# The chunked scan of an RWKV-7 layer on one Trainium2 core: two products on TensorE laced, keys of both chunks interleaved, one product moved from VectorE to GpSimd

## The chip, the cores and the metric

The kernel is one program on one core of a Trainium2 chip. The core has a TensorE (PE, matrix products), a VectorE (DVE), a ScalarE (ACT), a GpSimd (POOL), a SyncE (SP) that only issues transfers here, an on-chip SBUF and an accumulator memory PSUM of eight banks, into which TensorE writes. Each engine runs its own list of instructions in order; engines meet at semaphores. The metric is the device time of one execution of the whole program, in microseconds (us), as the median of several runs. Everything is in fp32, and each fp32 product on TensorE leaves two pairs of records in the trace, a weight load (PEld) and a matmul (PE): "x64" in a row of PE are 32 products.

## What is computed

The program is a network of two blocks. The change lies in one stage of the first block, a recurrence over 128-token tiles that holds, per head, a 64 x 64 state (16 heads, 64 channels each, width 1024):

```python
def wkv7_scan(s0, r, w, kk, a, k, v):
    def step(s, inp):
        r_t, w_t, kk_t, a_t, k_t, v_t = inp
        s_kk = jnp.einsum('bhvk,bhk->bhv', s, kk_t)
        s = (s * w_t[:, :, None, :] - s_kk[..., None] * (kk_t * a_t)[:, :, None, :]
             + v_t[..., None] * k_t[:, :, None, :])
        return s, jnp.einsum('bhvk,bhk->bhv', s, r_t)
...
    for d in range(2):
        yc, s_ctx = wkv7_scan(zero_state, *rwkv7_dir_inputs(cx, d, flip))
        yl, _ = wkv7_scan(s_ctx, *rwkv7_dir_inputs(lat, d, flip))
```

It runs in two directions d, each first over 256 context rows (`cx`) and then over 512 latent rows (`lat`); only the latent rows' outputs are used. `a` is a sigmoid of a low-rank product, `k` is multiplied by a factor that hangs on `a`, and `kk` is a normalised key.

## The kernel before

`stage_rwkv_scan` takes the recurrence in chunks of 64 rows. A tile n is 128 rows, one direction's, and holds two chunks, one in each half of the partitions; even n go forward, odd n backward. There are 12 tiles: n = 0 to 3 context, n = 4 to 11 latent. Inside a chunk the recurrence becomes the inverse of a unit triangular 64 x 64 matrix per head, built by doubling in six levels (1, 2, 4, ... 32), and between chunks a state is carried. `step` 0 and 1 of a tile are the first and the second chunk in time, and `rows_of` gives the half of the 128 rows that a chunk has.

What a level needs: VectorE transposes AT in blocks (L1112) and masks it with a constant into X (`level_mask`, L1120, two halves of eight heads, operands Y and a square of constants); TensorE multiplies X by AT (`level_change`, L834, one half after the other, for each head both chunks in turn, so that consecutive products lie on diagonal quarters of the 128 x 128 array); VectorE adds the result from PSUM to AT (`level_update`, L1129). Level 5 takes its transpose from PSUM and updates TT, the inverse.

TensorE's loop over n weaves three things, and fills with two of them the time in which it waits for the levels of the third:
- the tile n: score products, transposes, and the six levels;
- the tile n + 1: `prep_decay`, `prep_rate`, `prep_sums` (L862), the products that the decays and rates are made of;
- the tile n - 1: its outer chain. `b_times_v` (L878, B V into PSUM banks 2 and 3, rows of one chunk), `kappa_times_state` added to it, taken to SBUF by ScalarE as wb (`take_w`, L1049); `inverse_times` (L900: TT by wb, again into banks 2 and 3), taken by ScalarE as ub (`take_u`, L1055); `keys_to_state` (L915, tok_k by V) and, once ub is there, `betas_to_state` (L924, tok_b by ub), both summed in bank 4 + step, from which VectorE makes the new state (`new_state`, L1161 and L1164); and for latent tiles the outputs (`output_from_state`; `output_from_tile`, L950, which goes through all four quarters of the array in turn).

The order around the change is that of the loop's text. Between the levels stands, in the pass n:

```python
if nxt: prep_sums(n + 1)
if prev: b_times_v(n - 1, 1)
if now: level_change(n, 2)
if prev:
    inverse_times(n - 1, 0)
    keys_to_state(n - 1, 0)
    keys_to_state(n - 1, 1)
    betas_to_state(n - 1, 0)
if now: level_change(n, 3)
```

`b_times_v(n, 0)` comes at the end of the pass n, behind level 4. So B V and the inverse of a chunk are 16 heads each on one quarter of the array, one product after the other, and each half of the keys has two quarters.

On VectorE the same pass has, between `level_mask(n, 2)` and `level_update(n, 2)`, `prep_rates(n + 1)`: rate (L1139) and then the product of `tmp` by the key (L1140). `tmp` is the factor, written by ScalarE in eight instructions (`prep_factor`, L1033); `rate`, `tmp` and `ktil` are pieces of one array, and stand as x in the rows; `rkk` holds r, k and kk of the tile, 512 KB each, loaded by SyncE once the tile before has signalled `featured` and `keys_ready`. ScalarE goes on with the exponentials (L1041 to L1043) and signals `exped`; then GpSimd multiplies kappa by kk (L1082) and, after VectorE's `prep_beta` has signalled `featured`, ktil by tmp (L1085, then `keys_ready`). GpSimd's third work is TT = AT + I ahead of level 5 (L1091).

Of the kernel before, what the change touches and what calls it, by code (L numbers as in the profile page):

```python
# [659 lines left out]
def stage_rwkv_scan(k, y):  # L660

    nc, t = k.nc, k.t
    HP = D // P
# [5 lines left out]
    with ExitStack() as s:  # L669
# [66 lines left out]
        def chunk_of(n, step):  # L736
            return step if n % 2 == 0 else 1 - step
# [30 lines left out]
        with nc.Block() as block:  # L768
# [34 lines left out]
            def _(pe):  # L803
# [60 lines left out]
                                           start=True, stop=True)  # L864
                    mm.then_inc(sums_ps, 1)

                def b_times_v(n, step):
                    c = chunk_of(n, step)
                    r = rows_of(c)
                    if step == 0:  # L870
                        need(pe, bt_sb, n + 1)
                        need(pe, v_landed[n % 3], 16 * (n // 3 + 1))
                        need(pe, u_taken, 2 * n)
                    if step == 1:
                        need(pe, bt_sb, min(n + 2, TILES))
                    need(pe, gt_sb, outputs(min(n + step, TILES - 1)))
                    for h in range(2 * HP):
                        mm = pe.matmul(k.ps[r, 2 + h % 2, hcols(h)], BT[r, n % 2, slot(h), :],  # L878
                                       V[r, n % 3, h * C:(h + 1) * C], start=h < 2, stop=False)
                    mm.then_inc(bv_ps, 1)  # L880

                def kappa_times_state(n, step):
                    c = chunk_of(n, step)
# [5 lines left out]
                                       stop=h >= 2 * HP - 2)  # L889
                    mm.then_inc(w_ps, 1)  # L890

                def inverse_times(n, step):
                    r = rows_of(chunk_of(n, step))
                    need(pe, w_taken, 2 * n + step + 1)
                    if step == 0:
                        need(pe, updated, 2 * NL * (n + 1))
                        need(pe, bt_sb, min(n + 2, TILES))
                        need(pe, gt_sb, outputs(min(n + 1, TILES - 1)))
                    for h in range(2 * HP):
                        mm = pe.matmul(k.ps[r, 2 + h // 8, h % 8 * C:h % 8 * C + C], TT[r, slot(h), :],  # L900
                                       wb[r, h * C:(h + 1) * C], start=True, stop=True)
                    mm.then_inc(u_ps, 1)

                def keys_to_state(n, step):
                    if step == steps(n):
                        return
                    r = rows_of(chunk_of(n, step))
                    if n + 2 < TILES:
                        need(pe, exped, n + 3)
                    else:  # L910
                        need(pe, tok_taken, 2 * min(n + 2, TILES))
                        need(pe, state_new, states(n - 1))
                    for h in range(2 * HP):
                        cols = slice(h * C, (h + 1) * C)
                        pe.matmul(k.ps[half(h), 4 + step, hcols(h)], tok_k[r, n % 2, cols], V[r, n % 3, cols],  # L915
                                  start=h < 2, stop=False)

                def betas_to_state(n, step):
                    r = rows_of(chunk_of(n, step))
# [35 lines left out]
                for n in range(-1, TILES + 1):  # L955
                    now, nxt, prev = 0 <= n < TILES, n + 1 < TILES, n >= 1
                    if now:
                        need(pe, featured, n + 1)
                        need(pe, keys_ready, n + 1)
                        need(pe, w_taken, 2 * n - 1)  # L960
                        need(pe, u_taken, 2 * n - 2)
                        scores(beta, kappa[n % 3], 2, n).then_inc(at_ps, 1)
                        need(pe, y_added, outputs(n - 2))
                        turn(ktil, 6)
                        need(pe, state_new, states(n - 2))
                        turn(beta, 4)
                        need(pe, at_sb, 2 * n + 2)
                        scores(ktil, kappa[n % 3], 2, n).then_inc(bt_ps, 1)
                        if is_lat(n):
                            need(pe, tok_taken, 2 * n + 1)  # L970
                            scores(beta, rr[n % 3], 6, n).then_inc(qt_ps, 1)
                    if nxt:
                        prep_decay(n + 1)
                    if now:
                        level_change(n, 0)
                    if nxt:
                        prep_rate(n + 1)
                    if now:
                        if is_lat(n):
                            need(pe, bt_sb, n + 1)  # L980
                            scores(ktil, rr[n % 3], 2, n).then_inc(gt_ps, 1)
                        level_change(n, 1)
                    if nxt:
                        prep_sums(n + 1)
                    if prev:
                        b_times_v(n - 1, 1)
                    if now:
                        level_change(n, 2)
                    if prev:
                        inverse_times(n - 1, 0)  # L990
                        keys_to_state(n - 1, 0)
                        keys_to_state(n - 1, 1)
                        betas_to_state(n - 1, 0)
                    if now:
                        level_change(n, 3)
                    if prev:
                        kappa_times_state(n - 1, 1)
                        if is_lat(n - 1):
                            output_from_state(n - 1)
                        inverse_times(n - 1, 1)  # L1000
                    if now:
                        level_change(n, 4)
                    if prev:
                        betas_to_state(n - 1, 1)
                    if now:
                        b_times_v(n, 0)
                        last_turn(n)
                        kappa_times_state(n, 0)
                    if prev and is_lat(n - 1):
                        output_from_tile(n - 1)  # L1010
                    if now:
                        level_change(n, 5)
# [63 lines left out]
            def _(pool):  # L1076
                for n in range(-1, TILES):
                    now, nxt = n >= 0, n + 1 < TILES
                    if nxt:
                        need(pool, exped, n + 2)  # L1080
                        need(pool, rkk_landed, 48 * (n + 2))
                        pool.tensor_tensor(kappa[(n + 1) % 3][:, :, :], kappa[(n + 1) % 3][:, :, :], rkk[:, 2, :, :],  # L1082
                                           ALU.mult)
                        need(pool, featured, n + 2)
# [9 lines left out]
            def _(dve):  # L1094
# [40 lines left out]

                def prep_rates(n):
                    need(dve, rkk_landed, 48 * (n + 1))
                    need(dve, tmp_ready, n + 1)
                    dve.scalar_tensor_tensor(rate[:, :, :], rate[:, :, :], 1.0, rkk[:, 2, :, :], ALU.add, ALU.mult)  # L1139
                    dve.tensor_tensor(tmp[:, :, :], tmp[:, :, :], rkk[:, 1, :, :], ALU.mult)  # L1140
                    dve.drain()

                def prep_beta(n):
# [2363 lines left out]
```

## Time and profile before

| | us |
|---|---|
| median of 3 runs (lowest, highest) | 3768.14 (3761.12, 3775.26) |
| the profiled execution | 3768.12 |
| its span in the trace | 3766.3 |
| TensorE busy in the span | 3134.6 (83%) |
| VectorE busy | 1132.6 (30%) |
| ScalarE busy | 543.8 (14%) |
| GpSimd busy | 198.6 (5%) |

The profile is of one execution. Its shares are means over stages with different limits; the scan takes about 430 to 1000 us of the span, and only there do the changed lines run. A row of the order of time gives the start, the duration, and how many equal instructions follow without a break; matmuls overlap, so the distance between starts tells more than durations. In brackets stands the idle time ahead on that engine and what ended it.

### The profile page before, as it was taken

To read this page: it belongs to the slowest core of one execution; us is meant where nothing else is said; L and a number is where in the kernel's file an instruction comes from. 1 tells how busy PE (TensorE), PEld (TensorE's weight loads), DVE (VectorE), ACT (ScalarE), POOL (GpSimd) and SP (SyncE) were. 2 spreads that over 40 slices of the span, in tenths; PEclk is the share of its full clock that TensorE was granted. 3 is DMA by queue.
4 is the path that set the end of the run, shared out by engine and by line. 5 is a ranking of instruction groups with operands and counts; after the bars stand their busy time and mean duration, and the time that the engine had idled before them with its cause. 6 is when DMAs were issued, how large, how long until landed. Compare 5 with 4: busy or idle time off the path is not lost. (4 is left out here: it accounts for less than half of the span.)

```text
span 3766.3 us, 61862 instructions
## 1 busy us (share of the span) xinstructions
PE 3134.6 (83%) x27303; PEld 2145.5 (57%) x27303; DVE 1132.6 (30%) x1902; ACT 543.8 (14%) x995; POOL 198.6 (5%) x170
## 2 busy tenths in 40 slices
PE   3998489989888999985999999875977587887784
PEld 1454378888533444443999999862436254544442
DVE  0302477777542111345111111014013562111012
ACT  0001233333211000011000100101011141000000
POOL 0000012111100000000100000000000000100000
PEclk8999689999978999987999999887985698999997
DMA  8322312211304324614677777622100104899994
GB/s 350 120 70 77 92 50 55 68 51 27 141 13 119 102 75 152 250 38 152 202 273 276 238 268 279 239 87 97 67 1 0 62 0 201 350 426 427 427 427 154
DMA packets 246708, 612.13 MB, mean 163 GB/s; under 512 B 27188, under 2 KB 136278, under 8 KB 230968
## 3 DMA queue, kind: packets, MB, share of 16 engines
q1 hardware_dynamic: 217704, 522.93, 37.7%
q10 hardware_dynamic: 15968, 54.41, 3.8%
q0 software_dynamic: 12784, 30.99, 3.0%
q8 instruction: 212, 3.47, 0.4%
q14 instruction: 40, 0.33, 0.0%
HBM read 565.64 MB, written 42.63 MB: 162 GB/s over the span
## 5 line engine op out<-in xcount | busy, mean ns | idle before, releaser
L2648 PE MATMUL ps<-moe_xt,moe_wb 128*128 128x152 f32 (+1 forms) x3520 | 457.4, 292 | 2.3 <-DVE moe_xt L2810 2.3
L2648 PEld LDWEIGHTS ps<-moe_xt,moe_wb 128*128 128x128 f32 x3520 | 452.7, 194 | 2.9 <-issue 2.1
L1614 PE MATMUL ps<-ffn_h,ffn_wb 128*128 128x512 f32 x704 | 304.3, 595 | 15.5 <-PEq L1509 15.5
L2328 PE MATMUL ps<-hier_wb,hier_xt 128*64 128x256 f32 x2048 | 244.1, 394 | 73.4 <-DMA hier_wb<-in_expert_w_up 44.6
L2328 PEld LDWEIGHTS ps<-hier_wb,hier_xt 128*64 128x64 f32 x2048 | 160.5, 142 | 168.6 <-issue 62.0
L1614 PEld LDWEIGHTS ps<-ffn_h,ffn_wb 128*128 128x128 f32 x704 | 134.5, 191 | 185.4 <-issue 185.4
L2655 PE MATMUL ps<-moe_hT,moe_wb 128*128 128x152 f32 (+1 forms) x1760 | 227.2, 290 | 0.0
L2655 PEld LDWEIGHTS ps<-moe_hT,moe_wb 128*128 128x128 f32 x1760 | 222.7, 190 | 0.0
L834 PE MATMUL ps<-AT,X 64*64 64x64 f32 x4608 | 167.3, 229 | 35.3 <-DVE X L1120 18.9
L834 PEld LDWEIGHTS ps<-AT,X 64*64 64x64 f32 x4608 | 156.8, 143 | 47.0 <-issue 25.6
L1683 PE MATMUL ps<-ffn_g,ffn_wd 128*128 128x512 f32 x352 | 153.0, 598 | 2.6 <-PEq L1577 2.6
L2344 PE MATMUL ps<-hier_wb,hier_actT 128*64 128x512 f32 x512 | 118.3, 604 | 20.3 <-DMA hier_wb<-in_expert_w_down 14.5
L2931 PE MATMUL ps<-in_u,in_wb 128*128 128x512 f32 x256 | 112.8, 603 | 10.0 <-PEq L2858 10.0
L2814 DVE SCALAR_TENSOR_TENSOR moe_th<-moe_th,ps 128x152 f32<-128x152 f32 (+1 forms) x110 | 33.8, 307 | 286.1 <-ACT moe_th L2748 286.1
L1683 PEld LDWEIGHTS ps<-ffn_g,ffn_wd 128*128 128x128 f32 x352 | 67.4, 192 | 88.2 <-issue 88.2
L460 DVE SCALAR_TENSOR_TENSOR mix<-xx,vec,h 128x768 f32<-128x768 f32 (+1 forms) x48 | 43.6, 969 | 185.9 <-PE ps L528 152.7
L1642 DVE SCALAR_TENSOR_TENSOR ffn_th<-ffn_th,ps 128x512 f32<-128x512 f32 x22 | 15.1, 687 | 273.3 <-ACT ffn_th L1627 273.3
L2748 ACT ACTIVATE moe_th<-ps 128x152 f32<-128x152 f32 (+1 forms) x110 | 32.2, 293 | 421.2 <-PE ps L2648 421.2
L2931 PEld LDWEIGHTS ps<-in_u,in_wb 128*128 128x128 f32 x256 | 49.5, 194 | 73.2 <-issue 73.2
L1129 DVE TENSOR_TENSOR AT<-AT,ps 128x512 f32<-128x512 f32 x120 | 79.1, 684 | 32.6 <-PE ps L834 30.5
L2464 DVE COPY hier_xt<-ps 128x1024 f32<-128x1024 f32 x16 | 19.6, 1225 | 228.7 <-PE ps L2320 228.7
L2344 PEld LDWEIGHTS ps<-hier_wb,hier_actT 128*64 128x64 f32 x512 | 35.9, 138 | 80.0 <-issue 61.3
(487 smaller groups left out, 4061.8 us busy)
## 6 DMA issues: line engine op xcount, KB each, us to landing
moe_wb<-in_moe_w SPq DMA_DIRECT2D x60, 2048.0 KB, 10.4
hier_wb<-in_expert_w_gate SPq DMA_DIRECT2D x32, 2048.0 KB, 37.7
hier_wb<-in_expert_w_up SPq DMA_DIRECT2D x32, 2048.0 KB, 37.9
hier_wb<-in_expert_w_down SPq DMA_DIRECT2D x32, 2048.0 KB, 38.5
moe_wb<-in_moe_w SPq DMA_DIRECT2D x30, 1536.0 KB, 8.3
wb_ada<-in_ada_w SPq DMA_DIRECT2D x8, 3072.0 KB, 18.6
ada_late<-in_ada_w ACTq DMA_DIRECT2D x8, 3072.0 KB, 9.6
ffn_wb<-in_ffn_w SPq DMA_DIRECT2D x22, 1024.0 KB, 7.8
```

Of the source, the lines that this page charges most:

```text
L460: return dve.scalar_tensor_tensor(mix[:, n % 2, c, own], xx[:, c, own], k.v(f"mu{order[n]}")[:, c:c + 1], h[:, c, own], ALU.mult, ALU.add)
L834: mm = pe.matmul(k.ps[rows_of(c), g, q * C:(q + 1) * C], X[rows_of(c), at, :], AT[rows_of(c), at, :], start=True, stop=True)
L1129: dve.tensor_tensor(m, m, bank8(g), ALU.add).then_inc(updated, 1)
L1614: mm = pe.matmul(k.ps[:, bank + q, :], wb[:, j, q, c, o * P:(o + 1) * P], h[:, c, :], start=c == 0, stop=c == KC - 1)
L1683: mm = pe.matmul(k.ps[:, j, :], wd[:, j, c, :], g[:, c, :], start=c == 0, stop=c == FC - 1)
L2328: mm = pe.matmul(k.ps[both_halves(a), bank, 0:256], xs[:, c, :], wb[:, slot, at:at + 256], start=c == 0, stop=c == KC - 1)
L2344: mm = pe.matmul(k.ps[both_halves(a), 7, :], at_sb[:, c, :], wb[:, slot, at:at + 512], start=c == 0, stop=c == 3)
L2648: mm = pe.matmul(k.ps[:, bank, 0:width], wb[:, slot, at:at + P], xs[:, c, :], start=c == 0, stop=c == KC - 1)
L2655: mm = pe.matmul(out_columns(o, width), wb[:, slot, at:at + P], hT[:, f, 0:width], start=f == 0 and o % 3 == 0, stop=f == FC - 1 and (o % ...
L2748: return act.activation(th[:, slot, 0:width], k.ps[:, bank, 0:width], ACT.Tanh, scale=0.5)
L2814: dve.scalar_tensor_tensor(th[:, slot, 0:width], th[:, slot, 0:width], 1.0, k.ps[:, gate, 0:width], ALU.add, ALU.mult)
L2931: mm = pe.matmul(k.ps[:, e % 6, :], own[:, piece] if kind == "fm" else tokens[:, piece], tokens if kind == "fm" else own, start=c == 0, st ...
```

## The change

Three edits in `stage_rwkv_scan`.

1. On TensorE B V of the second chunk (`b_times_v(n - 1, 1)`) leaves its place ahead of level 2 and goes behind it, where its 16 products alternate, head by head, with the 16 of the first chunk's inverse (`inverse_and_second_b_times_v`). The two write different partitions of banks 2 and 3, and lie on diagonal quarters of the array. The waits of both come ahead of the first product.
2. `keys_to_state` goes through the heads once, and for each head does both chunks.
3. The product of the factor by the key, `tmp` by `rkk[:, 1]`, leaves VectorE (L1140) and goes to GpSimd, ahead of the kappa product, with waits for `tmp_ready` and for the loads, and a drain behind it. VectorE's rate gets a wait for `rate_tanh`.

```diff
@@ -864,20 +864,42 @@
                            start=True, stop=True)
     mm.then_inc(sums_ps, 1)
 
-def b_times_v(n, step):
-    c = chunk_of(n, step)
-    r = rows_of(c)
-    if step == 0:
-        need(pe, bt_sb, n + 1)
-        need(pe, v_landed[n % 3], 16 * (n // 3 + 1))
-        need(pe, u_taken, 2 * n)
-    if step == 1:
-        need(pe, bt_sb, min(n + 2, TILES))
-    need(pe, gt_sb, outputs(min(n + step, TILES - 1)))
+def one_b_times_v(n, step, h):
+    r = rows_of(chunk_of(n, step))
+    return pe.matmul(k.ps[r, 2 + h % 2, hcols(h)], BT[r, n % 2, slot(h), :],
+                     V[r, n % 3, h * C:(h + 1) * C], start=h < 2, stop=False)
+
+def one_inverse_times(n, step, h):
+    r = rows_of(chunk_of(n, step))
+    return pe.matmul(k.ps[r, 2 + h // 8, h % 8 * C:h % 8 * C + C], TT[r, slot(h), :],
+                     wb[r, h * C:(h + 1) * C], start=True, stop=True)
+
+def first_b_times_v(n):
+    need(pe, bt_sb, n + 1)
+    need(pe, v_landed[n % 3], 16 * (n // 3 + 1))
+    need(pe, u_taken, 2 * n)
+    need(pe, gt_sb, outputs(n))
     for h in range(2 * HP):
-        mm = pe.matmul(k.ps[r, 2 + h % 2, hcols(h)], BT[r, n % 2, slot(h), :],
-                       V[r, n % 3, h * C:(h + 1) * C], start=h < 2, stop=False)
+        mm = one_b_times_v(n, 0, h)
     mm.then_inc(bv_ps, 1)
+
+def inverse_and_second_b_times_v(n):
+    need(pe, w_taken, 2 * n + 1)
+    need(pe, updated, 2 * NL * (n + 1))
+    need(pe, bt_sb, min(n + 2, TILES))
+    need(pe, gt_sb, outputs(min(n + 1, TILES - 1)))
+    for h in range(2 * HP):
+        b = one_b_times_v(n, 1, h)
+        t_w = one_inverse_times(n, 0, h)
+        if h == 2 * HP - 1:
+            b.then_inc(bv_ps, 1)
+    t_w.then_inc(u_ps, 1)
+
+def second_inverse_times(n):
+    need(pe, w_taken, 2 * n + 2)
+    for h in range(2 * HP):
+        mm = one_inverse_times(n, 1, h)
+    mm.then_inc(u_ps, 1)
 
 def kappa_times_state(n, step):
     c = chunk_of(n, step)
@@ -889,31 +911,17 @@
                        stop=h >= 2 * HP - 2)
     mm.then_inc(w_ps, 1)
 
-def inverse_times(n, step):
-    r = rows_of(chunk_of(n, step))
-    need(pe, w_taken, 2 * n + step + 1)
-    if step == 0:
-        need(pe, updated, 2 * NL * (n + 1))
-        need(pe, bt_sb, min(n + 2, TILES))
-        need(pe, gt_sb, outputs(min(n + 1, TILES - 1)))
-    for h in range(2 * HP):
-        mm = pe.matmul(k.ps[r, 2 + h // 8, h % 8 * C:h % 8 * C + C], TT[r, slot(h), :],
-                       wb[r, h * C:(h + 1) * C], start=True, stop=True)
-    mm.then_inc(u_ps, 1)
-
-def keys_to_state(n, step):
-    if step == steps(n):
-        return
-    r = rows_of(chunk_of(n, step))
+def keys_to_state(n):
     if n + 2 < TILES:
         need(pe, exped, n + 3)
     else:
         need(pe, tok_taken, 2 * min(n + 2, TILES))
         need(pe, state_new, states(n - 1))
     for h in range(2 * HP):
-        cols = slice(h * C, (h + 1) * C)
-        pe.matmul(k.ps[half(h), 4 + step, hcols(h)], tok_k[r, n % 2, cols], V[r, n % 3, cols],
-                  start=h < 2, stop=False)
+        for step in range(steps(n)):
+            r, cols = rows_of(chunk_of(n, step)), slice(h * C, (h + 1) * C)
+            pe.matmul(k.ps[half(h), 4 + step, hcols(h)], tok_k[r, n % 2, cols], V[r, n % 3, cols],
+                      start=h < 2, stop=False)
 
 def betas_to_state(n, step):
     r = rows_of(chunk_of(n, step))
@@ -982,14 +990,11 @@
         level_change(n, 1)
     if nxt:
         prep_sums(n + 1)
-    if prev:
-        b_times_v(n - 1, 1)
     if now:
         level_change(n, 2)
     if prev:
-        inverse_times(n - 1, 0)
-        keys_to_state(n - 1, 0)
-        keys_to_state(n - 1, 1)
+        inverse_and_second_b_times_v(n - 1)
+        keys_to_state(n - 1)
         betas_to_state(n - 1, 0)
     if now:
         level_change(n, 3)
@@ -997,13 +1002,13 @@
         kappa_times_state(n - 1, 1)
         if is_lat(n - 1):
             output_from_state(n - 1)
-        inverse_times(n - 1, 1)
+        second_inverse_times(n - 1)
     if now:
         level_change(n, 4)
     if prev:
         betas_to_state(n - 1, 1)
     if now:
-        b_times_v(n, 0)
+        first_b_times_v(n)
         last_turn(n)
         kappa_times_state(n, 0)
     if prev and is_lat(n - 1):
@@ -1077,8 +1082,11 @@
 for n in range(-1, TILES):
     now, nxt = n >= 0, n + 1 < TILES
     if nxt:
+        need(pool, tmp_ready, n + 2)
+        need(pool, rkk_landed, 48 * (n + 2))
+        pool.tensor_tensor(tmp[:, :, :], tmp[:, :, :], rkk[:, 1, :, :], ALU.mult)
+        pool.drain()
         need(pool, exped, n + 2)
-        need(pool, rkk_landed, 48 * (n + 2))
         pool.tensor_tensor(kappa[(n + 1) % 3][:, :, :], kappa[(n + 1) % 3][:, :, :], rkk[:, 2, :, :],
                            ALU.mult)
         need(pool, featured, n + 2)
@@ -1135,9 +1143,9 @@
 
 def prep_rates(n):
     need(dve, rkk_landed, 48 * (n + 1))
+    need(dve, rate_tanh, n + 1)
     need(dve, tmp_ready, n + 1)
     dve.scalar_tensor_tensor(rate[:, :, :], rate[:, :, :], 1.0, rkk[:, 2, :, :], ALU.add, ALU.mult)
-    dve.tensor_tensor(tmp[:, :, :], tmp[:, :, :], rkk[:, 1, :, :], ALU.mult)
     dve.drain()
 
 def prep_beta(n):
```

TensorE's list between the sums and level 4 of a latent tile; B V is `V,BT`, the inverse `wb,TT`, the keys `V,tok_k`, the betas `ub,tok_b`. Before:

```order
L862 MATMUL ps<-sq,lw 128x128 x16
L878 MATMUL ps<-V,BT 64x64 x16
L834 MATMUL ps<-AT,X 64x64 x32
L900 MATMUL ps<-wb,TT 64x64 x16
L915 MATMUL ps<-V,tok_k 64x64 x32
L924 MATMUL ps<-ub,tok_b 64x64 x16
L834 MATMUL ps<-AT,X 64x64 x32
```

Changed, the start of the piece:

```order
L862 MATMUL ps<-sq,lw 128x128 x16
L834 MATMUL ps<-AT,X 64x64 x32
L869 MATMUL ps<-V,BT 64x64
L874 MATMUL ps<-wb,TT 64x64
L869 MATMUL ps<-V,BT 64x64
```

and its end, 32 products of the lace later:

```order
L869 MATMUL ps<-V,BT 64x64
L874 MATMUL ps<-wb,TT 64x64
L923 MATMUL ps<-V,tok_k 64x64 x32
L932 MATMUL ps<-ub,tok_b 64x64 x16
L834 MATMUL ps<-AT,X 64x64 x32
```

Level 2 now follows the sums directly, and B V stands between level 2 and the keys, one product of it ahead of each of the inverse.

VectorE's list in the same tile, with the semaphores that each waits for: level 1's update, level 2's transpose and mask, the rates, level 2's update. Before:

```order
L1129 TENSOR_TENSOR AT<-AT,ps 128x512 [waits change_ps] x2
L1112 STREAM_TRANSPOSE Y<-AT 128x512 [waits updated] x2
L1120 TENSOR_TENSOR X<-Y,sq 128x512 [waits flipped] x2
L1139 SCALAR_TENSOR_TENSOR x<-x,rkk 128x1024 [waits tmp_ready,rkk_landed]
L1140 TENSOR_TENSOR x<-x,rkk 128x1024
```

Changed:

```order
L1137 TENSOR_TENSOR AT<-AT,ps 128x512 [waits change_ps] x2
L1120 STREAM_TRANSPOSE Y<-AT 128x512 [waits updated] x2
L1128 TENSOR_TENSOR X<-Y,sq 128x512 [waits flipped] x2
L1148 SCALAR_TENSOR_TENSOR x<-x,rkk 128x1024 [waits tmp_ready,rate_tanh,rkk_landed]
L1137 TENSOR_TENSOR AT<-AT,ps 128x512 [waits change_ps] x2
```

The second instruction of the rates is gone, and the update follows the first.

GpSimd's list, one tile from the kappa product to the next tile's. Before:

```order
L1082 TENSOR_TENSOR kappa<-kappa,rkk 128x1024 [waits rkk_landed,exped]
L1085 TENSOR_TENSOR x<-x 128x1024 [waits featured]
L1091 TENSOR_TENSOR TT<-AT,sq 128x512 [waits updated,u_ps]
L1091 TENSOR_TENSOR TT<-AT,sq 128x512 [waits updated]
L1082 TENSOR_TENSOR kappa<-kappa,rkk 128x1024 [waits rkk_landed,exped]
```

Changed:

```order
L1087 TENSOR_TENSOR x<-x,rkk 128x1024 [waits rkk_landed,tmp_ready]
L1090 TENSOR_TENSOR kappa<-kappa,rkk 128x1024 [waits exped]
L1093 TENSOR_TENSOR x<-x 128x1024 [waits featured]
L1099 TENSOR_TENSOR TT<-AT,sq 128x512 [waits updated,u_ps]
L1099 TENSOR_TENSOR TT<-AT,sq 128x512 [waits updated]
```

The new product stands first, and no longer waits for the exponentials.

## Rows read from the trace of the kernel before

**Rows 1.** Stretches: length, busy PE, PEld, DVE, ACT, POOL; clock, DMA share, GB/s.

```profile
770.00:820.00 50.00, 45.60 (x1333) 43.16 (x1334) 38.00 (x60) 17.86 (x35) 7.65 (x4) 0.97 0.18 47
```

**Rows 2.** Groups of TensorE, 440 to 1000 us: busy time, mean ns; idle before.

```profile
L915 PE MATMUL ps<-V,tok_k 64*64 64x64 f32 x704 | 22.8, 220 | 0.0
...
L950 PE MATMUL ps<-GT,V 64*64 64x64 f32 x512 | 10.2, 220 | 2.1 <-ACT ub L1055 1.2 <-issue 0.9
```

**Rows 3.** TensorE in time, latent tile: start, duration, instruction, count [idle before].

```profile
767.51 2.08 PE L834 MATMUL ps<-AT,X 64*64 64x64 f32 x64 [0.40 <-DVE X L1120]
...
771.89 1.90 PE L878 MATMUL ps<-V,BT 64*64 64x64 f32 x29
773.58 0.27 PE L834 MATMUL ps<-AT,X 64*64 64x64 f32 x1
...
775.50 0.22 PE L900 MATMUL ps<-wb,TT 64*64 64x64 f32 x1
...
777.25 0.27 PE L915 MATMUL ps<-V,tok_k 64*64 64x64 f32 x1
...
778.84 0.27 PE L924 MATMUL ps<-ub,tok_b 64*64 64x64 f32 x2
...
779.71 0.27 PE L834 MATMUL ps<-AT,X 64*64 64x64 f32 x1
```

**Rows 4.** VectorE in time, the same tile.

```profile
772.19 1.25 DVE L1120 TENSOR_TENSOR X<-Y,sq 128x512 f32<-128x512 f32 x2
773.36 1.22 DVE L1139 SCALAR_TENSOR_TENSOR x<-x,rkk 128x1024 f32<-128x1024 f32 x1
774.49 1.22 DVE L1140 TENSOR_TENSOR x<-x,rkk 128x1024 f32<-128x1024 f32 x1
775.78 1.28 DVE L1129 TENSOR_TENSOR AT<-AT,ps 128x512 f32<-128x512 f32 x2
...
778.21 1.25 DVE L1120 TENSOR_TENSOR X<-Y,sq 128x512 f32<-128x512 f32 x2
```

**Rows 5.** ScalarE in time, the same tile.

```profile
768.34 3.19 ACT L1033 ACTIVATE x<-x,kar,kah 128x128 f32<-128x128 f32 x8
...
774.41 0.65 ACT L1043 ACTIVATE x<-ps 128x512 f32<-128x512 f32 x1
...
777.56 1.02 ACT L1055 ACTIVATE ub<-ps 64x1024 f32<-64x1024 f32 x1 [2.50 <-PE ps L900]
```

**Rows 6.** GpSimd in time, the same tile.

```profile
775.15 2.78 POOL L1082 TENSOR_TENSOR kappa<-kappa,rkk 128x1024 f32<-128x1024 f32 x1 [28.71 <-ACTq L1044]
```

**Rows 7.** Two lines of the code: ns lowest/median/highest, first and last start.

```profile
L1085 POOL TENSOR_TENSOR x<-x x12: 2337/2358/2368, 446.1 to 929.6; 128x1024 f32<-128x1024 f32 x12
...
L3372 DVE TENSOR_SCALAR at_pr<-at_pr,at_rz x32: 485/486/773, 2999.3 to 3091.0; 128x512 f32<-128x512 f32 x32
```

**Rows 8.** GpSimd and VectorE in time, a later stage, at the 773 ns.

```profile
3024.05 0.61 POOL L3301 COPY at_qz<-fm 64x512 f32 x1 [28.25 <-PE ps L3336]
...
3024.17 0.77 DVE L3372 TENSOR_SCALAR at_pr<-at_pr,at_rz 128x512 f32<-128x512 f32 x1
```

**Rows 9.** ScalarE, VectorE and TensorE in time, a context tile.

```profile
549.07 3.19 ACT L1033 ACTIVATE x<-x,kar,kah 128x128 f32<-128x128 f32 x8
...
552.20 1.25 DVE L1120 TENSOR_TENSOR X<-Y,sq 128x512 f32<-128x512 f32 x2
...
554.04 0.27 PE L834 MATMUL ps<-AT,X 64*64 64x64 f32 x1
```

**Rows 10.** TensorE in time, the first tile, level 3.

```profile
475.65 3.68 PE L834 MATMUL ps<-AT,X 64*64 64x64 f32 x64 [3.94 <-DVE X L1120]
```

**Rows 11.** TensorE in the last tile, level 2, and that stretch with its clock.

```profile
952.03 3.44 PE L834 MATMUL ps<-AT,X 64*64 64x64 f32 x64 [2.42 <-DVE X L1120]
...
952.00:955.00 3.00, 2.97 (x56) 2.97 (x58) 2.46 (x4) 0.00 (x0) 0.00 (x0) 0.50 0.00 0
```

## The prediction

> **What bounds the kernel now.** Only the scan changes, so only its stretch (about 440 to 1000 us) was read, first by busy time: in 50 us TensorE is busy for 45.6 and VectorE for 38 [rows 1]. Neither number says what a saving is worth, so the next views are the engines' orders of time in one latent tile, the one worked on from 755 to 801 us, around the place of the edit [rows 3 to 5]. See there which one ends last before each start. TensorE works without a gap: B V of the tile before (L878) at 771.89, the level 2 product (L834) at 773.58, the inverse products (L900) at 775.50, the keys (L915) at 777.25, the betas (L924) at 778.84, the level 3 product at 779.71 [rows 3]. The level 2 product needs the mask that VectorE starts at 772.19; two halves take 1.25 us [rows 4], so the first half is there about 0.7 us later (half of 1.25 and the handing over, an estimate), at 772.9. TensorE begins 0.68 us after that. B V, which fills 771.89 to 773.58, thus stands on the path for 0.68 us and covers a wait for VectorE for its other 1.0 us.
>
> **Lacing on TensorE.** A product leaves two records. Products on one quadrant follow each other at 53 ns a record (1.69 us for the 32 of B V); a level product, which alternates two diagonal quadrants, has 64 in 1.92 us, 30 ns each [rows 3]. The lace has the quadrants of the level product, so B V and inverse fall from 1.69 + 1.75 to 1.92 us. The keys get the four-quadrant order of the output from the tile (L950): 20 ns in place of 32 [rows 2], which takes their 1.59 us to 1.0.
>
> On the path stands something else. With B V gone, the level 2 product starts with its mask, at 772.9; the lace runs from 774.82 to 776.74; ScalarE starts copying 0.31 us after the last inverse product is issued and takes 1.02 [rows 3, 5]; with 0.05 for the handing over the betas start at 778.1, when the keys have been done for 0.4 us: their gain is hidden. 0.87 us of betas, and level 3 starts at 779.0. From level 2 to level 3 that is 6.09 us against 6.13 before, so a latent tile gains 0.68 + 0.04 = 0.72 and not the 2.1 us that TensorE saves. For a context tile the same reading gives 554.04 less 552.9, 1.1 us [rows 9]. With 7 latent tiles (0.7 to 0.8 each), 3 context tiles, about 0.1 lost in the last tile (its mask is late anyway) and 0.5 gained in the pass that ends the scan, this part alone is worth 9 us.
>
> **One product less on VectorE.** L1140 takes 1.22 us, and the level 2 update starts right behind it, at 775.78 [rows 4]. Without it the level 3 mask would start 1.2 us sooner than 778.21; but even from there its first half is ready at 778.9 and TensorE comes at 779.0. So I cost it at nothing in the tiles from 1 on, covered by the copy and the betas; only in tile 0, where TensorE waits 3.94 us for such a mask [rows 10], 1.2 us. Both edits alone: 10 us, 3758.
>
> **The same product on GpSimd.** It starts when the factor is written, 768.34 + 3.19 = 771.53 [rows 5], and takes 2.34 to 2.37 us as its like on GpSimd does [rows 7]: 771.6 to 774.0. VectorE's mask, which reads two SBUF operands, wants to start in the middle of it, at 772.19. Do they run beside each other? GpSimd's other product started at 775.15 and took 2.78 us in place of 2.36, while VectorE's L1140, also with two SBUF operands, ran on to 775.71: 0.42 more for 0.56 of overlap, and none of VectorE's work was longer [rows 4, 6, 7]. So one waits for the other. The updates and transposes behind it, with one SBUF operand, kept their length. For VectorE as the later one the trace has one near row: of 32 equal TENSOR_SCALARs one took 0.77 us instead of 0.49, and that one began 0.12 us into a GpSimd copy of 0.61 [rows 7, 8]. It finished as if it had been let in 0.2 us before the copy's end. No row shows a two-operand VectorE instruction beginning inside a GpSimd one, so the bounds are no wait at all and a wait to the end. I take the wait, less 0.2 us at most, since rows 8 are nearest.
>
> The Trainium skill (SBUF — State Buffer, "SBUF: two separate sides") says that a VectorE instruction with two SBUF inputs and a GpSimd instruction that reads SBUF exclude each other for a whole instruction, whichever starts first. By that rule too the mask waits for GpSimd's end; rows 6 and 8 agree as far as they go.
>
> Then the mask starts at 773.8 to 774.0, the level 2 product at 774.5 to 774.7 instead of 773.58, and with the 0.04 of the chain a latent tile loses 0.85 to 1.1: 1.0 x 7 = 7 us lost in place of 5 gained. Behind the masks VectorE's L1139 wants to start at 775.2, and GpSimd's kappa product, free to go at 775.06 + 0.1 [rows 5], wants the same moment; I let L1139 go first, since it is next in a queue already running, and kappa then ends at 778.7, before the level 3 mask. In a context tile the factor comes at 549.07 + 3.19 = 552.26, 0.06 after the first half-mask's start [rows 9], so GpSimd is the one that waits. Either VectorE keeps going (1.1 gained, of which kappa, late, can take all back at the level 3 mask) or GpSimd slips in before the second half (0.7 lost). I take nothing for these three and tile 0; the ends are 4.5 gained and 3.3 lost.
>
> **The clock.** TensorE would stand idle from 772.0 to 774.6 in each latent tile. After an idle 2.42 us before a level product, that product took 3.44 us, at a granted clock of 0.50, 1.2 GHz [rows 11], where one after 0.40 us of idle time took 2.08 [rows 3]: 1.4 us more. I take it for 4 of the 7 tiles, 6 us; the ends are none and all, 0 and 10.
>
> What I cost at nothing: the new wait on the tanh (older than the factor, which is waited for anyway); the wait for the factor on GpSimd, behind which stand kappa (needed only by the next tile) and the product with beta, ready 10 us later; B V's signal, now at 776.8, needed after the level 3 product; the loads, whose releaser (GpSimd's last product) moves with the rest. If that cover were gone, each would cost its own delay.
>
> Sum: 7 + 0 + 6 + 0.1 - 0.5 = 13 us more. The profiled execution took 3768.12 us (span 3766.3), the median of the runs shown is 3768.14; so 3781.
>
> **Rivals.** VectorE isn't held by GpSimd: the gains of the lace stay, 3758. For it: in rows 4 VectorE never lost; against it: rows 8. 20%.
>
> GpSimd gets its turn twice: it asks at 775.15, before L1139 has begun, and kappa's 2.3 us go in between. L1139 then ends at 778.7, the update follows, the level 3 mask starts at 781.2, its product at 781.9 instead of 780.7, and the new state behind the mask is late by the same again in part: 1.4 us more in a latent, 1.9 in a context tile, 3781 + 9.8 + 5.7 = 3797. It decides from 0.05 us of order between the two requests. For it: it may come first; against it: VectorE's instructions overlap by 0.08 us, and leave no hole. 20%.
>
> The lace doesn't overlap, because both its halves write the same two PSUM banks: 64 records at 53 ns, 3.4 us instead of 1.92, 1.5 x 11 = 16 us more, 3797. Against it: the level products also write one bank from two quadrants, at 30 ns [rows 3]. 5%. The Trainium skill (TensorEngine Tiling (Array Packing), "Gotcha 1: PSUM Pressure") says that different row tiles cannot access the same PSUM bank at once; the level product, whose two quadrants are different row tiles of one bank, speaks against it where the columns differ too.
>
> TensorE is the bound after all, and all it saves counts: (1.5 + 0.6) x 11 = 23 us, 3745. Against it: the wait for the mask and for the copy, above. 3%.
>
> **How the numbers follow.** The forecast, 3781, has 52%; by its own bounds (0.85 to 1.1 a tile, context 4.5 gained to 3.3 lost, clock 0 to 10) it lies between 3770 and 3789. The range reaches down to the first rival and up past the second, 3757 to 3803. 0.5% is 19 us (about what a measurement of this kernel can tell from no change), so the bounds are 3749 and 3787: faster 4% (the last rival and the low tail of the first), slower 35% (second and third rival, and the forecast's upper end), the rest within.
>
> **What would show it.** Right: in a latent tile a GpSimd product of 2.3 us beginning 0.1 us behind L1033, the level 2 mask longer or later than 1.25 us behind its transposes, and the level 2 product with idle time before it put down to that mask; the lace's 64 records in 1.9 us, the keys' in 1.0, and betas that wait for ub. Wrong: a mask of 1.25 us inside the GpSimd product (then 3758), a lace of over 3 us, or kappa ahead of L1139.

## The result and the profile after

The changed kernel takes 3778.14 us against 3769.33 us for the kernel before, medians of 16 runs each: a ratio of 1.0026, with a 95% interval of 1.0017 to 1.0035, so 9.8 us more (6.4 to 13.2); the two medians themselves differ by 8.8. The forecast was 3781, 13 us more. The profiled execution took 3775.8 us, with a span of 3774.0.

First the stretch of 50 us, as in [rows 1]: TensorE and VectorE are both less busy, and the mean clock is lower.

```profile
770.00:820.00 50.00, 42.94 (x1286) 40.50 (x1284) 35.74 (x54) 15.57 (x29) 10.57 (x5) 0.90 0.18 47
```

Then the order of time on TensorE in the latent tile that answers to [rows 3] (the sums L862, the level 2 and 3 products L834, the lace of L869 and L874, the keys L923, the betas L932):

```profile
771.50 2.08 PE L834 MATMUL ps<-AT,X 64*64 64x64 f32 x64 [0.40 <-DVE X L1128]
773.90 2.06 PE L862 MATMUL ps<-sq,lw 64*128 64x128 f32 x32 [0.32 <-DVE lw L1141]
778.59 3.41 PE L834 MATMUL ps<-AT,X 64*64 64x64 f32 x64 [2.64 <-DVE X L1128]
781.84 0.22 PE L874 MATMUL ps<-wb,TT 64*64 64x64 f32 x1
781.84 0.22 PE L869 MATMUL ps<-V,BT 64*64 64x64 f32 x1
...
783.59 0.27 PE L923 MATMUL ps<-V,tok_k 64*64 64x64 f32 x2
...
785.02 1.08 PE L932 MATMUL ps<-ub,tok_b 64*64 64x64 f32 x29 [0.22 <-ACT ub L1060]
785.89 0.27 PE L834 MATMUL ps<-AT,X 64*64 64x64 f32 x1
```

TensorE stands idle for 2.64 us until the mask (L1128) is there. Why the mask is late, VectorE shows (the answer to [rows 4]), and behind it ScalarE's factor (to [rows 5]) and GpSimd (to [rows 6]):

```profile
776.18 2.96 DVE L1128 TENSOR_TENSOR X<-Y,sq 128x512 f32<-128x512 f32 x2
779.06 1.21 DVE L1148 SCALAR_TENSOR_TENSOR x<-x,rkk 128x1024 f32<-128x1024 f32 x1
```

```profile
772.34 3.19 ACT L1038 ACTIVATE x<-x,kar,kah 128x128 f32<-128x128 f32 x8
```

```profile
775.63 2.35 POOL L1087 TENSOR_TENSOR x<-x,rkk 128x1024 f32<-128x1024 f32 x1 [24.60 <-ACTq L1040]
779.15 3.35 POOL L1090 TENSOR_TENSOR kappa<-kappa,rkk 128x1024 f32<-128x1024 f32 x1 [1.16 <-ACTq L1049]
```

GpSimd's product runs from 775.63 to 777.98. The two halves of the mask, 1.25 us in [rows 4], take 2.96; TensorE gets the first half at 778.59. GpSimd's kappa product in turn waits for VectorE's rate (L1148), 3.35 instead of 2.35 us. The level 2 product then runs for 3.41 us, where the level 1 product above it took 2.08, at a granted clock near 0.5, 1.2 GHz (columns as in [rows 1]):

```profile
778.00:781.00 3.00, 2.41 (x46) 2.41 (x47) 2.66 (x4) 1.05 (x3) 1.85 (x1) 0.52 0.02 5
```

In a context tile (to [rows 9]) VectorE had begun the first half when GpSimd asked. GpSimd got in between the two halves:

```profile
552.53 3.41 DVE L1128 TENSOR_TENSOR X<-Y,sq 128x512 f32<-128x512 f32 x2
555.87 1.21 DVE L1148 SCALAR_TENSOR_TENSOR x<-x,rkk 128x1024 f32<-128x1024 f32 x1
```

```profile
552.71 2.69 POOL L1087 TENSOR_TENSOR x<-x,rkk 128x1024 f32<-128x1024 f32 x1 [18.10 <-ACTq L1040]
555.85 3.45 POOL L1090 TENSOR_TENSOR x<-x,rkk 128x1024 f32<-128x1024 f32 x1 [0.46 <-ACTq L1049]
```

```profile
553.23 1.15 PE L834 MATMUL ps<-AT,X 64*64 64x64 f32 x32 [0.59 <-DVE X L1128]
556.00 1.78 PE L834 MATMUL ps<-AT,X 64*64 64x64 f32 x32 [1.61 <-DVE X L1128]
557.56 0.31 PE L869 MATMUL ps<-V,BT 64*64 64x64 f32 x1
```

L1090 is the kappa product. Here the second half of the level 2 product waits another 1.61 us, and the lace behind it runs at the lower level:

```profile
557.50:560.00 2.50, 2.50 (x58) 2.50 (x56) 2.50 (x5) 0.00 (x0) 1.80 (x1) 0.56 0.00 0
```

Over the whole scan, the masks' line of VectorE, before and after (groups: busy time, mean ns):

```profile
L1120 DVE TENSOR_TENSOR X<-Y,sq 128x512 f32<-128x512 f32 x120 | 75.0, 663 | 0.0
```

```profile
L1128 DVE TENSOR_TENSOR X<-Y,sq 128x512 f32<-128x512 f32 x120 | 95.7, 838 | 0.0
```

20.7 us more for the same 120 masks. For TensorE's level products, the idle time put down to the masks (before: 18.9 us in all):

```profile
L834 PE MATMUL ps<-AT,X 64*64 64x64 f32 x4608 | 170.1, 231 | 60.5 <-DVE X L1128 46.0 <-issue 14.5
```

### The profile page after: what moved, and what is told of

It reads as the page before. It is cut to its first block and busy times, and to the rows that moved or that the text cites. A ratio compares the mean times of both kernels' runs of the same rounds, so it can differ in the third digit from the quotient of the medians.

```text
span 3774.0 us, 61865 instructions
## 1 busy us (share of the span) xinstructions
PE 3110.3 (82%) x27303; PEld 2123.0 (56%) x27303; DVE 1142.3 (30%) x1890; ACT 544.5 (14%) x995; POOL 237.5 (6%) x182
## 5 line engine op out<-in xcount | busy, mean ns | idle before, releaser
L834 PE MATMUL ps<-AT,X 64*64 64x64 f32 x4608 | 170.1, 231 | 60.5 <-DVE X L1128 46.0
L834 PEld LDWEIGHTS ps<-AT,X 64*64 64x64 f32 x4608 | 158.8, 145 | 74.6 <-DVE X L1128 51.1
L2352 PE MATMUL ps<-hier_wb,hier_actT 128*64 128x512 f32 x512 | 118.5, 604 | 20.3 <-DMA hier_wb<-in_expert_w_down 13.5
L1128 DVE TENSOR_TENSOR X<-Y,sq 128x512 f32<-128x512 f32 x120 | 95.7, 838 | 0.0
```

Source lines behind the costliest of these rows:

```text
L834: mm = pe.matmul(k.ps[rows_of(c), g, q * C:(q + 1) * C], X[rows_of(c), at, :], AT[rows_of(c), at, :], start=True, stop=True)
L1128: dve.tensor_tensor(group(X, g), m, wide(f"c_off{LEVELS[l]}", 1 - n % 2), ALU.mult).then_inc(masked, 1)
L2352: mm = pe.matmul(k.ps[both_halves(a), 7, :], at_sb[:, c, :], wb[:, slot, at:at + 512], start=c == 0, stop=c == 3)
```

## The experiments

The kernels were judged by time against the kernel before on the same chip, and by two distances that can be read in every trace: from the start of the level 1 product to that of level 2, and from level 2 to level 3. Latent tiles are n = 4 to 10, context tiles n = 1 to 3; us.

| kernel | ratio to before (95%) | 1 to 2, latent | 2 to 3, latent | 1 to 2, context | 2 to 3, context |
|---|---|---|---|---|---|
| before | 1 | 6.07-6.19 | 6.01-6.13 | 5.68-5.80 | 6.01-6.13 |
| changed | 1.0026 (1.0017-1.0035) | 7.08-7.09 | 5.85-6.02, three at 7.30-7.40 | 4.66 | 7.80, 9.23, 9.35 |
| changed, product on VectorE | 0.9962 (0.9948-0.9975) | 5.38 | 6.02-6.03 | 4.66 | 6.02-6.03 |
| lace alone | 0.9957 (0.9940-0.9973) | 5.38-5.39 | 6.02-6.13 | 4.66 | 6.02-6.13 |
| keys alone | 0.9986 (0.9972-1.0000) | 6.07-6.19 | 5.81-5.92 | 5.68-5.80 | 5.81-5.92 |
| before, product on GpSimd | 1.0031 (1.0020-1.0043) | 7.08-7.09 | 6.01-6.13 | 5.68-5.80 | 8.10-8.21 |
| changed, GpSimd late | 0.9956 (0.9944-0.9969) | 5.38-5.39 | 5.85-5.97 | 4.66 | 5.85-5.97 |
| changed, GpSimd behind the mask | 0.9997 (0.9984-1.0010) | 5.38-5.39 | 7.01-7.04 | 4.66 | 7.01-7.02 |
| changed, filler on TensorE | 1.0035 (1.0023-1.0046) | 7.08-7.10 | 5.85-6.09 | 6.38 | 7.53 |
| changed, copy on GpSimd | one run | 5.75 | 5.85-6.02 | 4.66 | 6.37-6.48 |
| GpSimd late, lace first | 0.9952 (0.9938-0.9965); again 0.9944 (0.9928-0.9960) | 6.30 | 4.61-4.62 | 5.91 | 4.61-4.62 |
| GpSimd late, lace cut in two | 0.9951 (0.9935-0.9968) | 5.38 | 5.23-5.24 | 4.98 | 5.26-5.27 |

**The product back on VectorE**, with the waits that belong to it, all else as changed (the edit's main lines):

```diff
-pool.tensor_tensor(tmp[:, :, :], tmp[:, :, :], rkk[:, 1, :, :], ALU.mult)
+dve.tensor_tensor(tmp[:, :, :], tmp[:, :, :], rkk[:, 1, :, :], ALU.mult)
```

> The changed kernel with the product of factor and key back on VectorE; lace and interleaved keys stay. Theory 1 (GpSimd's product holds VectorE's level 2 mask, and the idle time that follows costs clock): 8 to 10 us less than the kernel before; from the level 1 product's start to the level 2 product's 5.3 to 5.5 us in latent tiles (before 6.07 to 6.19, changed 7.08), 4.66 in context tiles; no level 2 product at half clock. Rival A (B V was a needed cover, so the new order on TensorE is itself the loss): 5 to 9 us more than before, as the changed kernel.

14 us less than before (9 to 20), and the distance fell to 5.38: rival A is out. The new order on TensorE is a gain by itself.

**Only the product moved**, TensorE's order as before:

> The kernel before with nothing but the move of the product to GpSimd. Theory 1: level 2's mask is held in latent tiles until GpSimd ends, so the level 2 product starts 1.0 us later (level 1 to level 2 about 7.1 us); in context tiles the second half of the mask is held and level 2 to level 3 grows by 1 to 1.6 us; the idle time is about 1 us because B V covers the rest, so the clock stays high: 8 to 12 us more than before. Rival A: within 2 us of before, since TensorE's order is that of before.

11.7 us more (7.5 to 16). Level 1 to level 2 is 7.08 us with B V ahead of level 2 and 7.08 without it. That is why the parts don't add up: -14 and +11.7 should make -2, and the whole made +9.8. The lace gains by taking B V off the path ahead of level 2; a mask that comes after B V's end in either order leaves it nothing to gain there. In context tiles the price was above what was expected (8.1 to 8.2 against 7.0 to 7.7).

**GpSimd's product late**, behind kappa, the level 3 mask and the new state:

```diff
+pool.tensor_tensor(kappa[(n + 1) % 3][:, :, :], kappa[(n + 1) % 3][:, :, :], rkk[:, 2, :, :],
+                   ALU.mult)
...
+if now:
+    need(pool, masked, 2 * NL * n + 2 * 3 + 2)
+if n >= 1:
+    need(pool, state_new, states(n - 2) + 1)
 pool.tensor_tensor(tmp[:, :, :], tmp[:, :, :], rkk[:, 1, :, :], ALU.mult)
```

> The changed kernel, but GpSimd makes the kappa product first and the product of factor and key only after the level 3 mask and the new state of the tile before, where VectorE has no instruction with two SBUF operands for 2 us. Theory 1: as with the product on VectorE or a little better, 8 to 12 us less than before; mask pairs of 1.25 us again, level 1 to level 2 5.3 to 5.5 us in latent tiles. Rival B (it is not the moment but GpSimd's added 2.4 us a tile that costs, through the keys and the loads behind them): 5 to 9 us more than before, as the changed kernel.

16.6 us less (12 to 21): rival B is out, GpSimd's added time costs nothing that the times show where it meets no mask of level 2. GpSimd and VectorE in one latent tile of this run:

```profile
758.01 2.37 POOL L1087 TENSOR_TENSOR kappa<-kappa,rkk 128x1024 f32<-128x1024 f32 x1 [27.56 <-ACTq L1049]
763.67 2.37 POOL L1094 TENSOR_TENSOR x<-x,rkk 128x1024 f32<-128x1024 f32 x1 [3.28 <-DVE N L1176]
```

```profile
759.93 1.61 DVE L1132 TENSOR_TENSOR X<-Y,sq 128x512 f32<-128x512 f32 x2
...
763.41 1.28 DVE L1141 TENSOR_TENSOR AT<-AT,ps 128x512 f32<-128x512 f32 x2
764.61 1.30 DVE L1124 STREAM_TRANSPOSE Y<-AT 128x512 f32<-128x512 f32 x2
765.83 1.36 DVE L1132 TENSOR_TENSOR X<-Y,sq 128x512 f32<-128x512 f32 x2
```

Update (one operand in PSUM) and transpose (one operand) run beside the product at their usual 1.28 and 1.30; only the masks, with two SBUF operands, stretch: by 0.36 behind kappa, by 0.11 at the product's end.

**GpSimd's product behind the level 2 mask**:

```diff
+if now:
+    need(pool, masked, 2 * NL * n + 2 * 2 + 2)
 pool.tensor_tensor(tmp[:, :, :], tmp[:, :, :], rkk[:, 1, :, :], ALU.mult)
```

> The changed kernel, but GpSimd's product waits for VectorE's level 2 mask. Theory 1: the mask is not held (level 1 to level 2 5.4 us in latent and 4.66 in context tiles); VectorE's rate follows the mask at once, GpSimd waits for it and then runs beside update and transposes, but its kappa product comes 1.5 us later than in the changed kernel's place would allow and meets the level 3 mask: level 2 to level 3 6.0 to 7.2 us; 4 to 12 us less than before. If GpSimd gets in ahead of the rate, the rate, the update and the level 3 mask are late by 2 us: level 2 to level 3 7.5 to 8 us, and the time within 4 us of before. Rival B (GpSimd's added time costs wherever it stands): as the changed kernel, 8 to 12 us more than before.

Level 2's mask is free, and the hold has moved to level 3's, as theory 1 had it; the row of VectorE is a latent tile's:

```profile
771.75 3.39 DVE L1130 TENSOR_TENSOR X<-Y,sq 128x512 f32<-128x512 f32 x2
```

The distances are those expected. The time, 1 us less (6 less to 4 more), is above the 4 to 12 less expected: 7.0 is near the upper end of what was given for level 2 to level 3.

**Filler on TensorE** in the wait: `filler`, behind the level 1 update, makes 20 x 2 products of AT by AT into banks 0 and 1, where the level 2 product overwrites them:

```diff
 if now:
+    filler(n)
     level_change(n, 2)
```

> The changed kernel with 40 extra products on TensorE (AT by AT into the banks that the level 2 product then overwrites; their results are not used) between the sums and the level 2 product, where TensorE waits for the held mask; about 2.4 us, which end before the mask does. Clock part of theory 1 (idle time ahead of level 2 drops the granted clock, and the products behind it run at 1.2 GHz): level 2 to level 3 is 5.9 to 6.0 us in all latent tiles (changed kernel: 7.3 to 7.4 in three of seven) and about 7.6 in all context tiles (changed: 7.8 to 9.4), so 5 to 10 us less than the changed kernel, within 4 us of the kernel before. Rival D (the longer product comes from the hold itself, not from idle time): as the changed kernel, 8 to 12 us more than before.

The clock part holds in the latent tiles: TensorE's rows there,

```profile
779.72 2.55 PE L842 MATMUL ps<-AT 64*64 64x64 f32 x80
782.41 2.08 PE L834 MATMUL ps<-AT,X 64*64 64x64 f32 x64
```

show a level 2 product of 2.08 us although the mask was held as long (2.95 us), and all seven tiles are at 5.85 to 6.09. So it is idle time that made the longer products, and rival D is out. The other traces agree: with 0.62 to 1.30 us of idle time ahead of it (product on VectorE, only the product moved, GpSimd late, lace alone, GpSimd behind the mask, copy) none of 42 latent level 2 products was slow, and with 2.62 to 2.64 us three of seven were. The time did not follow: 13 us more than before. In the context tiles the filler itself took the place of the wait (6.38 + 7.53 against 4.66 + 9.23 in tile 2, and against 4.66 + 7.80 in tile 3, where the clock had not fallen). In four latent tiles (5, 6, 8 and 9) the way from level 4 to level 5 grew from 9.4 (11.5 in tile 5) to between 11.8 and 13.1 us; in tiles 6, 8 and 9 the last step of the pass shrank by 2.3 to 4.5, in tile 5 it did not. Part of TensorE's idle time of the kind "issue" had moved, from the level products (14.5 us in the changed kernel) to the output from the tile, which stands ahead of level 5:

```profile
L834 PE MATMUL ps<-AT,X 64*64 64x64 f32 x4608 | 162.8, 226 | 28.4 <-DVE X L1136 22.8 <-issue 5.5
...
L965 PE MATMUL ps<-QT,ub 64*64 64x64 f32 x512 | 11.7, 230 | 10.5 <-issue 10.5
```

In the one profiled execution the sum of the tiles 1 to 11 is 7.6 us less than in the changed kernel's, but the median of the runs isn't. That execution was the fastest of the twelve (3769.45 against a median of 3776.66), so its trace shows less time than the median run had; where the others lost theirs stays open.

**One operand on GpSimd**, a copy of the key in place of the product (the factor is left out of k):

```diff
-pool.tensor_tensor(tmp[:, :, :], tmp[:, :, :], rkk[:, 1, :, :], ALU.mult)
+pool.tensor_copy(tmp[:, :, :], rkk[:, 1, :, :])
```

> The changed kernel with GpSimd's product turned into a copy of the key at the same place (one SBUF operand in place of two; the factor is left out of k, so the values differ). By the copies of a later stage (0.61 us for half as many columns) it takes about 1.2 us. If any GpSimd instruction on SBUF holds a VectorE instruction with two SBUF operands: the first half of the level 2 mask in latent tiles ends when the copy ends, about 1.2 us after its own start instead of 0.67 (changed kernel 2.35). If only a GpSimd instruction with two SBUF operands does: all halves of the mask take 0.63 to 0.7 us there.

```profile
761.61 1.04 POOL L1087 COPY x<-rkk 128x1024 f32<-128x1024 f32 x1 [24.87 <-ACTq L1040]
```

```profile
762.18 1.62 DVE L1128 TENSOR_TENSOR X<-Y,sq 128x512 f32<-128x512 f32 x2
```

The pair takes 1.62 instead of 1.25. A copy holds the mask too, for as long as it runs: TensorE's distance is 5.75, between 5.38 (nothing there) and 7.08 (a product of 2.35).

**Lace alone** and **keys alone**:

```diff
-for h in range(2 * HP):
-    for step in range(steps(n)):
+for step in range(steps(n)):
+    for h in range(2 * HP):
```

> The lace alone: product on VectorE, and the keys of the two chunks one after the other as before. If the keys' gain is hidden behind the copy of ub: level 2 to level 3 stays at 6.0 us as in the run with lace and keys, and the time within 2 us of that run. If it is hidden only in part (keys of 1.75 us end 0.35 us after ub is there): 6.3 to 6.4 us, and 3 to 4 us more than that run, which is still 6 to 12 us less than before.

> The kernel before with nothing but the interleaved keys. The keys take 1.0 to 1.1 us in place of 1.75 to 1.86; the betas then wait for ub, which is there 0.2 us before the old start of the betas: level 2 to level 3 falls by 0.2 us at most, 0 to 2.5 us less than before. If the keys were on the path: 0.7 us a tile, 7 us less.

Without the interleaved keys level 2 to level 3 is 6.02 to 6.13, with them 6.02 to 6.03: hidden behind ub, as the prediction said, but for up to 0.1 in every other tile. Alone on the kernel before they bring 0.2 a tile, the wait for ub that was left. The time agrees (5 us less, 0 to 11), though it can't tell 2 from 7.

**Two orders that go further.** The lace ahead of level 2, where the wait for VectorE is, and the same lace cut in two, each with the late GpSimd product:

```diff
 if nxt:
     prep_sums(n + 1)
+if prev:
+    inverse_and_second_b_times_v(n - 1)
 if now:
     level_change(n, 2)
 if prev:
-    inverse_and_second_b_times_v(n - 1)
```

> As the run with the late GpSimd product, but the lace of B V and inverse stands ahead of the level 2 product, where B V alone stood before; behind level 2 come only keys and betas. Theory 1, with the wait for VectorE's level 2 mask as what bounds that place: the lace covers the wait (level 1 to level 2 6.1 to 6.3 us), the copy of ub is done long before the betas, and the level 3 product follows VectorE's own chain from mask to mask: level 2 to level 3 4.0 to 4.8 us in place of 6.0, so 12 to 20 us less than before. Rival C (level 3 hangs on something else than ub, such as the update of level 2 or the exponentials ahead of the keys): level 2 to level 3 stays at 5.5 us or more, and the time within 5 us of before.

> The version with the whole lace ahead of level 2 once more, beside the cut one on the same chip: 12 to 24 us less than the kernel before; level 1 to level 2 6.3 and level 2 to level 3 4.6 us in latent tiles.

> As the run with the lace ahead of level 2 and the late GpSimd product, but with the lace cut in two: eight heads ahead of the level 2 product and eight behind it. Half a lace (0.95 us) fits the wait for the mask: level 1 to level 2 5.4 us in latent tiles in place of 6.3; behind level 2, half a lace, the copy of ub and the betas: level 2 to level 3 5.0 to 5.2 us in place of 4.6. Sum 10.4 to 10.6 in place of 10.9, so 3 to 5 us less than the uncut version. If level 2 to level 3 comes out at 5.5 us or more, no gain over it.

With the lace first, ub is copied long before the betas, and the next wait is for VectorE's own chain, as the row of the level 3 product shows (the view ends at 768, inside that product):

```profile
765.42 1.15 PE L932 MATMUL ps<-ub,tok_b 64*64 64x64 f32 x32
767.29 0.92 PE L834 MATMUL ps<-AT,X 64*64 64x64 f32 x24 [0.72 <-DVE X L1133]
```

18 and 21 us less than before; rival C is out. From level 1 to level 3 a latent tile needs 12.2 us before, 11.4 with the product on VectorE, 10.9 with the lace first and 10.6 with the lace cut. The last 0.3 can't be seen in the times: the cut version was expected 3 to 5 us under the uncut, and beside it on the same chip it came out 2.6 above (0.9951 against 0.9944), with intervals that overlap.

## Why the prediction came out as it did

The direction and the mechanism were right, the sum nearly so, and in part by errors that met. From the first level product of tile 0 to the last of tile 11 the two traces differ by 11.5 us (521.3 before, 532.8 after). The spans differ by 7.7: the end of the scan behind that product took 0.8 less, and another 3.0 less lie in stages that are the same in both and have no explanation here. By the prediction's terms, from the distances of all tiles:

| term | predicted | in the traces |
|---|---|---|
| latent tiles, mask held | 7.0 | 5.6 (6.6 ahead of level 2, less 0.15 a tile behind it) |
| latent tiles, clock | 6 (4 of 7 tiles at 1.4) | 4.4 (3 tiles at 1.3 to 1.6) |
| context tiles | 0 (-4.5 to 3.3) | 4.9 (2.2, 2.1, 0.6) |
| last tile | 0.1 | 2.1 |
| tile 0 | 0 | -2.2 (held as well, 1.0 more; its later steps 3.3 less) |
| end of the scan (not in the 11.5) | -0.5 | -0.8 |
| level 4 to 5, and other steps | 0 | -3.2 |

**The hold** is what was forecast from [rows 6, 8]: the mask waits for GpSimd's end. It began at 776.18 and its first half was done 0.55 us after GpSimd was. The first rival, that VectorE isn't held, is out. The Trainium skill (SBUF — State Buffer, "SBUF: two separate sides") has a VectorE instruction with two SBUF inputs and a GpSimd instruction that reads SBUF exclude each other for a whole instruction, whichever starts first. The held masks (2.36 us for 0.65) and kappa (3.35 for 2.36) agree, and so does the copy with one operand.

**Rival two**, kappa ahead of the rate, didn't come about: rate at 779.06, kappa asking at 779.15; and in a context tile, where kappa asked 0.02 us sooner than the rate, the rate still took its 1.21. **The lace** overlapped: 64 records from 781.84 to 783.65, 1.81 us; the keys' 64 in 0.99, and the betas then waited 0.22 us for ub, as forecast. That rival is out, and that TensorE is the bound is out by its idle time.

**The step that failed** is the context tiles. "I take nothing" stood for a choice between two ends, 4.5 gained and 3.3 lost; 4.9 were lost. GpSimd got in between the halves in all three; without the clock that costs what the prediction had for this end, 0.7 a tile (tile 3: 4.66 + 7.80 against 5.68 + 6.13, 0.65 more). But the 1.61 us of waiting in the middle of the level 2 product also took the clock down in tiles 1 and 2, for 1.5 us each, and the clock had been counted for latent tiles alone.

The last tile failed by the same omission, the clock, but not by the hold: no tile follows it, so GpSimd has no product there, and its masks take 1.25 us. The product of [rows 11] is that tile's level 1 product; its level 2 product, before and after, is

```profile
958.05 2.08 PE L834 MATMUL ps<-AT,X 64*64 64x64 f32 x64 [0.72 <-DVE X L1120]
```

```profile
967.47 3.68 PE L834 MATMUL ps<-AT,X 64*64 64x64 f32 x64 [2.57 <-DVE X L1128]
```

B V had covered that wait. With the lace behind level 2 it is open, and level 2 and the lace run at 1.2 GHz (granted clock 0.50 from 967.4 to 972.7). The runs with the product on VectorE lose there as well (level 1 to level 3 takes 12.3 us with the product back, 13.5 with the lace alone, 11.9 before), so this loss is the lace's own.

That the sum came within 4 us is partly luck: 7.0 us lost where 0.1 was forecast (context and last tile) met 5.4 gained where 0 was (tile 0 and the steps away from the edits).

**The smaller edits**: both TensorE edits by themselves were put at 9 us less and came to 14 (9 to 20); with the product off VectorE as well, and GpSimd out of the way, they were put at 10 and came to 16.6 (12 to 21). L1140 at nothing holds for level 2 to level 3 within 0.2 us, and not for tile 0: with the product off VectorE and out of the way, tile 0 is 6.9 us shorter (44.2 to 37.3) than with the product on VectorE, much of it by level products that ran at 2.4 GHz instead of 1.2 (the level 3 product's records start over 1.86 us instead of 3.37). Which products run at the lower level differs from kernel to kernel away from the edits too (the level 4 product of tiles 2 and 3 did before, and not after: most of the -3.2 above); and from one execution to the next: of the lace first, one and the same kernel in two runs, tile 0 took 41.9 us in one and 37.4 in the other, its level 3 product's records starting over 3.37 and over 1.86 us, behind 3.48 us of idle time in both. So the tile 0 and the level 4 to 5 rows of the table can be chance, and the clock's share of tile 0 isn't L1140's.

## To carry to other kernels

Before work is moved to GpSimd, look at what VectorE does in the same microseconds: in these runs an elementwise instruction there held each VectorE mask (two SBUF operands) that came inside it until it ended, and an engine "that has time" is then paid for by the one that has none. Put it beside instructions that read PSUM or have one operand, with a wait that keeps it there; here 26 us lie between two places of the same product (ratios 1.0026 and 0.9956). And look for the place where work covers a wait: with GpSimd late in both, the lace ahead of the wait for the mask takes 10.9 us from level 1 to level 3, and behind it 11.2 to 11.4. The times (18 and 21 us less than before, against 16.6) point the same way, but their intervals overlap, so that gain is shown in the distances alone.

## What the runs showed of the hardware

VectorE's next instruction in line doesn't always keep GpSimd out. Between two halves of a mask issued back to back, GpSimd, which had asked during the first, ran first, in all four tiles where it asked then (0 to 3; in tile 2 first half at 552.53, GpSimd to 555.40, second half done at 555.94). But kappa, whose record starts at 555.85, within the end of that second half, came behind the rate, which started at 555.87 and took its usual 1.21. A held VectorE instruction ends 0.55 us after GpSimd's end, against 0.65 for one alone. An idle time of 1.61 us in the middle of a level 2 product was followed by the lower clock in two of three context tiles; 2.6 us ahead of a whole one, in three of seven latent tiles; 3.48 ahead of one kernel's level 3 product in tile 0, in one of two executions.
